# Modulation products with the weights stationary and nine conditioning vectors moving

## The edit

The weights become the stationary operand, in tiles of 128 by 128, and the nine conditioning vectors move. A unit has 16 products that accumulate over the eight slices of the contraction, for each of two halves of 128 channels, and the result stands with channels on the partitions. The item `ada_out`, its transposes, the copy on ScalarE and the reduction on VectorE are gone; VectorE adds the bias straight from PSUM. A unit takes one slot of the ring in place of two. In the FFN the pair stands after the sums of the first half of the next weights instead of before them.

```diff
@@ make_plan @@
+    ada_units = []
     def ada():
-        ada_out()
-        if len(ada_units) < ADA_UNITS:
...
+        ada_units.append(Item("ada", k=len(ada_units), misc=take("misc")))
+        items.append(ada_units[-1])
@@ woven @@
                 next(steps)()
-                if ada_open:
-                    ada_out()
                 token()
                 piece()
             if 0 <= i - 2 < 16:
                 next(steps)()
+                next_of(after_values)
                 if adas:
                     ada()
                     adas -= 1
                 else:
                     token()
-                next_of(after_values)
@@ ffn @@
-            pair = []
-            if layer == 0:
-                for _ in range(2):
-                    pair.append(Item("ada", k=len(ada_units), misc=take("misc")))
...
             up.r = take("part")
             items.append(Item("split", of=up))
             items.append(Item("w_sums", of=up, which=0))
+            if layer == 0:
+                for _ in range(2):
+                    ada()
             items.append(Item("down_tile", of=down, m=4))
-            for a in pair:
-                items.append(Item("ada_out", k=a.k, misc=take("misc")))
@@ ScalarE @@
-                    act.activation(ada_rows[rows_at(it.k)], misc(it.misc)[:, 0:256], ACT.Copy)\
-                        .then_inc(left(it.misc), 1)
@@ VectorE @@
-                    quarters = misc(it.misc)[:, 0:2 * P].rearrange("p (m q c) -> p m c q", m=2, q=4)
-                    own(dve.tensor_reduce(out, quarters[:, :, 0:9, :], AX_X, ALU.add))
-                    dve.tensor_tensor(out, out, vecs[:, col:col + 2].unsqueeze(2).to_broadcast([P, 2, 9]), ALU.add)\
+                    made = misc(it.misc)[:, 0:32].rearrange("p (m c) -> p m c", m=2)
+                    dve.tensor_tensor(out, made[:, :, 0:9], vecs[:, col:col + 2].unsqueeze(2).to_broadcast([P, 2, 9]), ALU.add)\
                         .then_inc(left(it.misc), 1)
@@ TensorE @@
-                    for k in range(KT):
-                        j = S_TOK * (k % 4)
-                        mm = pe.matmul(misc(it.misc)[j:j + S_TOK, 0:256], cs[:, k, :], w[:, k, :],
-                                       start=(k < 4), stop=(k >= 4), skip_group_check=True)
-                    mm.then_inc(misc_ready, 1)
-                elif it.kind == "ada_out":
-
-                    misc_evacuated(pe, ada_misc[it.k])
-                    misc_slot(it.misc)
                     for m in range(2):
-                        mm = pe.transpose(misc(it.misc)[:, m * P:m * P + P], ada_rows[rows_at(it.k)][:, m * P:m * P + P], ident)
+                        for k in range(KT):
+                            mm = pe.matmul(misc(it.misc)[:, 16 * m:16 * m + 9], w[:, k, m * P:m * P + P], cs[:, k, 0:9],
+                                           start=(k == 0), stop=(k == KT - 1))
                     mm.then_inc(misc_ready, 1)
```

More of the change, by code:

```diff
@@ L209, in make_plan @@
     items = []
[L210 to L215, removed]
+    ada_units = []
     def ada():
-        ada_out()
-        if len(ada_units) < ADA_UNITS:
-            ada_units.append(Item("ada", k=len(ada_units), misc=take("misc")))
-            ada_open.append(ada_units[-1])
-            items.append(ada_units[-1])
+        ada_units.append(Item("ada", k=len(ada_units), misc=take("misc")))
+        items.append(ada_units[-1])
     def dense(kind, weights, col, **kw):
@@ L302, in first_rows @@
     def first_rows(p):
-        for k in (p, 4 + p):
-            items.append(Item("ada_out", k=k, misc=take("misc")))
         items.append(Item("first_h", k=p))
@@ L553, in ffn @@
                 items.append(Item("down_tile", of=down, m=m))
-            pair = []
-            if layer == 0:
-                for _ in range(2):
-                    pair.append(Item("ada", k=len(ada_units), misc=take("misc")))
-                    ada_units.append(pair[-1])
-                    items.append(pair[-1])
             up.r = take("part")
@@ L709, in build_trunk @@
     tab_s = at("tab_s", R_V + 2560, [N_BUCKETS, 3, HPG, S_TOK])
-    ada_rows = [at("ada_rows0", R_HH + 25600, [P, 256]), at("ada_rows1", R_HH + 26624, [P, 256]),
-                at("ada_rows2", R_X + 32768, [P, 256]), at("ada_rows3", small[0] - 2048, [P, 256]),
-                at("ada_rows4", small[0] - 1024, [P, 256])]
     xr = at("xr", R_HL, [P, KT, TOK])
@@ L961, in out_rows @@
             return y_rows[:, n, :] if n < 8 else y_last
-        def rows_at(k):
-            return k // 4 if k < 8 else 2 if k < 28 else 3 + k % 2
-        ada_outs = [it for it in plan if it.kind == "ada_out"]
         ada_units = [it for it in plan if it.kind == "ada"]
@@ L1123, in build_trunk @@
         norms = {it.n: it for it in plan if it.kind == "bound"}
-        ada_misc = {it.k: it.misc for it in plan if it.kind == "ada"}
         by_role = {(it.role, it.j or it.g or 0): it for it in dense_items if it.kind == "project" and it.role[0:2] != "f_"}
@@ L1858, in scales @@
                 g0 = (V_FFN if it.which else V_MIX) + 8 * it.layer
-                misc_evacuated(dve, ada_outs[4 * c + 3].misc)
+                misc_evacuated(dve, ada_units[4 * c + 3].misc)
                 dve.scalar_tensor_tensor(mod[:, c, :, :], mod[:, c, :, :], 1.0,
@@ L2192, in _ @@
                     pair = slice(2 * p, 2 * p + 2)
-                    misc_evacuated(dve, ada_outs[2 * p].misc)
-                    misc_evacuated(dve, ada_outs[2 * p + 1].misc)
+                    misc_evacuated(dve, ada_units[2 * p].misc)
+                    misc_evacuated(dve, ada_units[2 * p + 1].misc)
                     dve.scalar_tensor_tensor(mod[:, 1, pair, :], mod[:, 1, pair, :], 1.0,
@@ L2228, in _ @@
                     dve.engine_nop().then_inc(left(q), 1)
-                elif it.kind == "ada_out":
+                elif it.kind == "ada":
                     layer, cb = divmod(it.k, 24)
@@ L2781, in _ @@
                         pool.wait_ge(sc_max, 32)
-                        misc_evacuated(pool, ada_outs[27].misc)
+                        misc_evacuated(pool, ada_units[27].misc)
                     else:
@@ L2800, in _ @@
                 elif it.kind == "c_load":
-                    misc_evacuated(pool, ada_outs[-1].misc)
+                    misc_evacuated(pool, ada_units[-1].misc)
                     pool.dma_start(cst_rows, A["state_c_conv"][0].rearrange("b t c -> (b t) c")).then_inc(c_loaded, 16)
```

## The computation

```python
def _trunk(x, c, P, a_bufs, kv_bufs, c_bufs):
    N = x.shape[0]
    ...
    cs = jax.nn.silu(c)
    for layer in range(DEPTH):
        mod = (cs @ P['ada_w'][layer] + P['ada_b'][layer]).reshape(N, 6, 1, D_MODEL)
        h = _rmsnorm(x, P['norm_mix_g'][layer]) * (1 + mod[:, 1]) + mod[:, 0]
        ...
        x = x + mod[:, 2] * mix
        h = _rmsnorm(x, P['norm_ffn_g'][layer]) * (1 + mod[:, 4]) + mod[:, 3]
        gu = h @ P['ffn_w_gate_up'][layer]
        x = x + mod[:, 5] * ((jax.nn.silu(gu[..., :FFN_HIDDEN]) * gu[..., FFN_HIDDEN:]) @ P['ffn_w_down'][layer])
```

## Baseline

| | |
|---|---|
| time, median of 3 runs | 2458.12 us (2452.4 to 2459.11) |
| the profiled execution | 2461.06 us, span 2459.3 us |
| TensorE busy | 2393.5 us (97%) |
| VectorE, ScalarE, GpSimd busy | 1171.8, 693.8, 767.3 us |
| 25 to 90 us (first units) | TensorE busy 57.71 of 65.00 us, clock 0.87, DMA share 0.88 |
| 90 to 545 us (20 woven units) | TensorE busy 426.51 of 455.00 us, clock 0.98 |
| 800 to 1300 us (pairs in the FFN) | TensorE busy 500.00 of 500.00 us, clock 1.00 |

### One profiled run, no edit

One profiled execution on the slowest core, in us unless ns is written; L12 is line 12 of the kernel. 1 busy time (PEld: TensorE's weight loads), 2 busy tenths in 40 slices (PEclk: granted clock), 3 DMA queues, 4 the chain that ended last, 5 costly groups with the idle time before them and its releaser, 6 DMA issues.

```text
span 2459.3 us, 37048 instructions
## 1 busy us (share of the span) xinstructions
PE 2393.5 (97%) x15703; PEld 2277.0 (93%) x15703; DVE 1171.8 (48%) x2225; ACT 693.8 (28%) x1056; POOL 767.3 (31%) x650
## 2 busy tenths in 40 slices
PE   7999998999999999999999999999999999999998
PEld 5997877678999999999999999988999999999998
DVE  5277653456444444344445411546544444444445
ACT  5122233426322222122224311144412222122224
POOL 3221120113244333334333332122443333433431
PEclk8999999999999999999999999999999999999999
DMA  9424342861221222222222678311111111111111
GB/s 305 161 67 144 118 138 77 295 236 35 69 86 57 79 71 86 69 86 86 69 86 69 213 269 296 119 36 35 35 52 46 41 52 52 35 52 52 52 52 71
DMA packets 163969, 249.12 MB, mean 101 GB/s; under 512 B 6164, under 2 KB 150825, under 8 KB 162526
## 3 DMA queue, kind: packets, MB, share of 16 engines
q1 hardware_dynamic: 150762, 179.29, 22.2%
q0 software_dynamic: 4784, 63.31, 7.4%
q10 hardware_dynamic: 8260, 4.15, 0.6%
HBM read 228.04 MB, written 62.54 MB: 118 GB/s over the span
## 4 chain that ended last, share of the span: by engine, by line
PE 76%; DVE 2%; ACT 1%; issue 0%; ACTq 0%; DVEq 0%
PE ps L2832 32%; PE ps L2872 12%; PE ps L2870 11%; PE ps L2871 11%; PE ps L3023 3%; PE ps L2976 3%; PE ps L3158 1%; DVE x L1870 1%; PE ps L3046 0%; PE ps L3350 0%; PE ps L3193 0%; PE ps L3367 0%; DVE nt L1909 0%; DVE tmp L2430 0%; PE ps L3313 0%
## 5 line engine op out<-in xcount | busy, mean ns | idle before, releaser
L2832 PE MATMUL ps<-h_hi,w_slot 128*128 128x352 f32 x2112 | 539.3, 329 | 6.1 <-ACT tmp L1389 2.9
L2630 POOL TENSOR_TENSOR w_slot<-w_raw,w_slot 128x512 fp32r<-128x512 f32 x240 | 303.9, 1298 | 682.0 <-DVE w_sum L2023 555.5
L2832 PE MATMUL ps<-f_hi,w_slot 128*128 128x352 f32 x1920 | 470.3, 324 | 0.0
L2872 PE MATMUL ps<-h_hi,w_slot 128*128 128x352 f32 x1280 | 413.3, 323 | 0.0
L2870 PE MATMUL ps<-h_hi,w_slot 128*128 128x352 f32 x1280 | 412.9, 323 | 0.0
L2871 PE MATMUL ps<-h_lo,w_slot 128*128 128x352 f32 x1280 | 411.2, 321 | 0.0
L1960 DVE SCALAR_TENSOR_TENSOR x<-ps,mod,x 128x704 f32<-128x704 f32 (+1 forms) x384 | 270.5, 746 | 290.8 <-PE ps L2832 290.2
L2832 PEld LDWEIGHTS ps<-h_hi,w_slot 128*128 128x128 f32 x2112 | 371.8, 189 | 25.3 <-issue 21.9
L2616 POOL TENSOR_TENSOR w_slot<-w_raw,w_slot 128x512 fp32r<-128x512 f32 x132 | 177.6, 1372 | 535.7 <-ACT w_slot L1384 527.2
L2832 PE MATMUL ps<-h_lo,w_slot 128*128 128x352 f32 x1056 | 340.2, 322 | 0.0
L2832 PEld LDWEIGHTS ps<-f_hi,w_slot 128*128 128x128 f32 x1920 | 334.2, 188 | 4.9 <-issue 4.1
(11 more groups left out here) (398 smaller groups left out, 3215.0 us busy)
## 6 DMA issues: line engine op xcount, KB each, us to landing
w_raw<-in_ada_w SPq DMA_DIRECT2D x48, 1024.0 KB, 6.0
w_raw<-in_ffn_w_gate_up SPq DMA_DIRECT2D x44, 1024.0 KB, 5.1
out_kv_sample<-in_cache_b_kv POOLq DMA_DIRECT2D x8, 4088.0 KB, 20.7
w_raw<-in_ffn_w_down SPq DMA_DIRECT2D x22, 1024.0 KB, 4.9
w_raw<-in_e_w_in SPq DMA_DIRECT2D x11, 1024.0 KB, 5.5
w_raw<-in_o_w_in SPq DMA_DIRECT2D x10, 1024.0 KB, 16.2
cache<-in_cache_b_kv SPq DMA_DIRECT2D x16, 512.0 KB, 6.1
out_kv_sample<-in_cache_b_kv POOLq DMA_DIRECT2D x8, 1016.0 KB, 8.8
```

Of the source, the lines that this page charges most:

```text
L2630: pool.tensor_tensor(w_slot[slot_of(it.raw)][:, c], w_raw[it.raw.slot][:, c], w_slot[it.hi[0]].bitcast(F32)[:, c], ALU.subtract).then_inc( ...
L2832: mm = pe.matmul(big(t)[:, b, 0:BLK], wt, xt[:, k, b * BLK:b * BLK + BLK], start=(k == 0 and n == 0), stop=(k == K - 1 and n == 2))
L2872: return pe.matmul(bank(it, j), w_low, x_high, start=False, stop=last, skip_group_check=True)
```

## On the chip

The edit cost 8.2% of the run time.

| | before | after |
|---|---|---|
| time, median | 2456.02 us (4 runs, 2452.4 to 2459.11) | 2661.78 us (4 runs, 2648.49 to 2667.22) |
| ratio | | 1.0819, 95% interval 1.0797 to 1.0841 |
| span of the profiled execution | 2459.3 us | 2646.7 us |

The kernel became 8.2% slower.

What follows compares the result with a forecast made beforehand. TensorE, busy for 97% of the span, was taken to bound the kernel: 2458 + 93 (new products less old products and transposes) - 10 (waits, hiding) + 45 (clock falls) = 2586 us, range 2530 to 2650 us.

Steps and rivals of the forecast that it cites:

- TensorE bounds the kernel, so the cost of a modulation unit lengthens the end almost one for one: TensorE, busy for 97% of the span and never idle from 800 to 1300 us, passes on nearly all unit costs.
- 93 us more for passes of 0.105 us each: In the 48 units, 161 us of new products replace 68.5 us of old products and transposes: 93 us more.
- 17 us of transposes and 10 us of waits and hiding taken back: 17.0 us of TensorE transposes go; ended evacuation waits and the first eight units' hiding behind weight transfers return 10 us.
- 45 us for falls of the clock: Most of the ten FFN pairs and some of 20 single units lower TensorE's clock, some 3 us each on average.
- the sum without clock falls: The whole kernel's time without the clock term, given as the low end of the range, 2530 us.
- The way to the other side, wide passes that overlap until a unit costs 1.4 us and the kernel takes 2448 us: In the units, overlapping wide stationary passes cost about 1.4 us again; removed waits and transposes leave 2448 us; no chance given.

## Looking back

### Why the prediction was right in direction and wrong in size

**The main cause.** The kernel became 205 us slower for two reasons of about equal size. The new products take 1,536 passes (a product with its weight load) of 0.112 us each, in place of 768 passes that overlap to 51.5 us in all; and with only 9 moving columns in a pass TensorE's granted clock falls to half around nearly every modulation unit (the products of 256 output channels; there are 48), though the engine stays busy. Measured piece by piece, by medians: without the transposes, copies and sums, in the new order, the kernel gains 22.0 us (the old products alone, not turned, ran in 2434.8 us against 2456.8); making the products with the weights stationary costs 111.7 us at nearly full clock (2546.5 us with 128 moving columns); moving only 9 columns costs 115.3 us more through the clock (2661.8 us). -22.0 + 111.7 + 115.3 = 205.0 us.

**TensorE bounds the kernel, so the cost of a modulation unit lengthens the end almost one for one: right.** With half of the stationary-weight products left out at 128 columns the kernel was 79.7 us faster for 768 passes less, which by their busy time were worth 86.1 us (181.4 - 95.3).

**93 us more for passes of 0.105 us each: right within a tenth.** The prediction set 161 us of new products against 51.5 us of old ones, 109.5 us more; between the run with the old products alone and the one with 128 moving columns the end moved by 111.7 us. Part of that closeness is luck. At full clock the passes start 0.112 us apart in the traces, which makes 172 us of 1,536 passes, and the group was busy for 181.4 us; by the end time of the run with half the products left out a pass cost only 0.104 us. So the passes were some 11 us longer than set, and not all of their time reached the end. The Trainium skill, "TensorE: Matmul & The Clock Gate", section "LDWEIGHTS (loading the stationary operand)", puts a weight load at its number of columns over 1.2 GHz, 107 ns for 128. The trace is within 5% of that at full clock, with 112 ns from pass to pass, and not at the half clock, where the passes start 213 ns apart and 3 us held 15 in place of 29. The old orientation loads 32 columns and has four products side by side, 0.067 us a pass (51.5 us over 768); the new one loads 128 columns and has nothing beside them. The passes start 0.112 us apart with 9, 64 and 128 moving columns, so few moving columns are no saving: the load sets the pace.

**17 us of transposes and 10 us of waits and hiding taken back: nearly right.** The prediction took back 27 us, which include some hiding of the new products behind the weight transfers; 22.0 us were measured, in a run without the new products, so without that hiding. Taken together, the prediction's sum without the clock is 83 us above before, and 89.7 us were measured with 128 moving columns (2546.5 against 2456.8). Waits at attention's value products for the modulation's evacuation, 3.8 us before, are gone. Little was hidden in the first stage, up to the second input projection: it grew from 77.1 to 86.6 us even at full clock, and to 108.7 us with 9 columns.

**45 us for falls of the clock: the step that failed.** The prediction had the mechanism, drawn from thin products elsewhere in the kernel that ran at a falling clock while the engine was busy. But it expected "most of these ten pairs and some of the 20 single units" to lower the clock, at 3 us each; 45 us is fifteen falls. The clock cost 115.3 us, because nearly every unit lowered it. The clock record of the changed kernel shows a fall in each of the ten pairs and 17 among the 20 single units, 27 in all; the trace with 128 columns has none in the pairs and one among the single units. Between these two traces the stage of the pairs lost 44.7 us, 4.5 us a fall, and that of the single units 33.1 us, 1.9 us a fall. The mean of the 27 is 2.9 us, so the 3 us were right as a mean and for neither kind; the number of falls was wrong. The first eight units were left out of the term altogether: they had four falls and a mean clock of 0.73 in their stage, which lost 22.1 us more. That makes 102.3 us with the 2.4 us of the last stage, by the two traces, and 13.0 us less than between the medians. The traced execution of the changed kernel is its fastest, at a mean clock of 0.950; the other three had 0.946 to 0.942, so they lost more to the clock, and no trace shows where. A check by another road: one minus the mean clock, times the length of a stage, is what the lower clock costs a busy engine. For the first three stages of the changed kernel that is 29.3, 42.7 and 56.5 us, with 128 columns 1.7, 3.9 and 13.7 us: 109 us apart.

**The range, 2530 to 2650 us, missed by 12 us** for this term alone; with the clock at its measured cost the prediction's own sum, 2458 + 93 - 10 + 115, is 2656 us, which is above the range too. The range had its low end wrong as well: the sum without clock falls is 2541 us, and not the 2530 us that were called so.

**The way to the other side, wide passes that overlap until a unit costs 1.4 us and the kernel takes 2448 us, did not come about.** A unit took 3.6 us at full clock, half of a pair's 7.28 us.

### What to carry to other kernels

Choose the stationary operand by counting passes and their columns on both sides: in this kernel a pass with 128 stationary fp32 columns took 0.112 us at full clock, however few columns moved. Where thin products can't be avoided among dense work, look at the granted clock beside the busy share; the price of a fall goes on into the dense work behind it. In this kernel moving the same nine vectors repeated to fill 128 columns took no longer per pass at full clock and gave 115 us back, but it was still 3.6% slower than the old orientation with its transposes.

### What the runs showed of the hardware

TensorE's clock fell from 2.4 to 1.2 GHz while matmuls and weight loads were busy for all of the stretch; what changed between the run with the falls and one almost without them was only how many columns moved beside each weight load (9, against 128). Between them, 64 columns gave a mean clock of 0.994 in one execution and of 0.989 to 0.983 in three. The Trainium skill, "TensorE: Matmul & The Clock Gate", section "Part 1: The HAM clock gate (the "warmup" mystery)", has a gate that grants the clock by how busy the array has been, halved when idle. The trace agrees with the two levels; here the lower one was also granted while the engine was busy by its records, for 3.00 of 3.00 us. What the gate counts as busy, no run here shows.

The times also scatter more where the mean clock differs from one execution to the next: the four executions with 9 columns lie 18.7 us apart (mean clocks 0.950 to 0.942), those with 64 columns 18.6 us (0.994 to 0.983), and those with 128 columns 4.2 us (0.993 to 0.994).
